# Broadcasting four modulation rows by matmul instead of by DMA, in a decoder step

### Which function is being tuned?

```python
def decoder_layer(x, c, ...):
    mod = (jax.nn.silu(c) @ ada_w + ada_b)[:, None, :]
    shift1, scale1, gate1, shift2, scale2, gate2 = jnp.split(mod, 6, axis=-1)
    h = rmsnorm(x, norm1_g) * (1 + scale1) + shift1
    mix, new_states = token_mixer(h, ...)      # z = h @ w_in, four branches, w_branch, w_out
    x = x + gate1 * mix
    h = rmsnorm(x, norm2_g) * (1 + scale2) + shift2
    f = moe_ffn(h, ...)                        # router, 64 experts of width 256, a shared expert
    x = x + gate2 * f
    return x, new_states
```

### Which lines change?

The rows no longer go through DRAM. A constant `sel8` of 9 x 128 holds ones in its last row and zeros elsewhere; TensorE multiplies it with `mod`, in two float32 matmuls of 512 columns for a row, which puts the prompt's row into all 128 partitions of two PSUM banks, and ScalarE copies each bank into `bc`. Rows 0 to 2 are made right behind the branch that completes them, row 3 behind the router's product. GpSimd's `spread`, with its two DMAs a row, and its wait for all four rows are gone.

```diff
         elif kind == "br":
             n = BR_ORDER.index(j)
             out += [("pr", j, d) for d in range(4)] + [("ada", 5 + 2 * n)] + [("pr", j, d) for d in range(4, KT)]
+            if n < 3:
+                out += [("bc", n, h) for h in range(2)]
...
-    out += ["logit", ("shared_gate", 0), ("shared_up", 0), "slot", ("shared_gate", 1), ("shared_up", 1), "lists"]
+    out += ["logit", ("bc", 3, 0), ("bc", 3, 1), ("shared_gate", 0), ("shared_up", 0), "slot", ("shared_gate", 1), ("shared_up", 1), "lists"]
...
+            g.memset(sel8[:], 0.0)
...
+            g.affine_select(out=sel8[:], in_=sel8[:], compare_op=ALU.not_equal, fill=1.0, base=-NS,
+                            pattern=[[0, P]], channel_multiplier=1)
...
-            def spread(i):
-
-                await_freed(pool, ("ada", 5 + 2 * i))
-                if i == 0:
-                    await_freed(pool, "wsT")
-                if i == 2:
-                    pool.wait_ge(S["g2_rows"], 1)
-                if i in (1, 3):
-                    pool.wait_ge(S["st_stored"], 6 * 16)
-                g.dma_start(h_table[i:i + 1], mod[NS:NC_ROWS, i * D:(i + 1) * D]).then_inc(S["row_out"], 16)
-                pool.wait_ge(S["row_out"], 16 * (i + 1))
-                need(pool, S["rows_spread"], 16 * i)
-                g.dma_start(bc[:, i, :], h_table[i:i + 1, :].to_broadcast([P, D])).then_inc(S["rows_spread"], 16)
-
-            for i in range(4):
-                spread(i)
-            pool.wait_ge(S["rows_spread"], 4 * 16)
...
+            def spread(i):
+
+                for h in range(2):
+                    out = claim(("bc", i, h))
+                    at = i * D + h * BLK
+                    full(mm(out, sel8[:, :], mod[:, at:at + BLK], start=True, stop=True), ("bc", i, h))
...
+                if n < 3:
+                    await_freed(pe, ("ada", 5 + 2 * n))
+                    if n == 2:
+                        pe.wait_ge(S["g2_rows"], 1)
+                    spread(n)
...
             full(last, "logit")
+            await_freed(pe, ("ada", 11))
+            spread(3)
...
+            def spread_out(i):
+
+                for h in range(2):
+                    b = await_full(ac, ("bc", i, h))
+                    if i in (1, 3):
+                        ac.wait_ge(S["st_stored"], 6 * 16)
+                    free(F(bc[:, i, h * BLK:(h + 1) * BLK], b[:, :], ACT.Copy), ("bc", i, h))
...
+                if n:
+                    spread_out(n - 1)
                 for d in range(KT):
                     while_pe_on("win", 8 + 2 * k + d // 4, d // 2 % 2, d % 2)
...
             free(last, "logit")
+            spread_out(3)
...
-            ve.wait_ge(S["rows_spread"], 3 * 16)
+            await_freed(ve, ("bc", 0, 1))
+            await_freed(ve, ("bc", 2, 1))
...
-                ve.wait_ge(S["rows_spread"], 4 * 16)
+                await_freed(ve, ("bc", 3, 1))
```

More of the change, by code:

```diff
@@ L229, in bass_decoder_step @@
         cmean = sb("cmean", [P, P])
+        sel8 = sb("sel8", [NC_ROWS, P])
         rc = sb("rc", [P, 16])
@@ L321, in bass_decoder_step @@
         ada_full = [sem(f"ada_full{s}") for s in range(4)]
-        names = """cnt_ready ld_c ya_ready v_stored row_out rows_spread sh_load ld_mod2 consts tables_zero x2_sq
+        names = """cnt_ready ld_c ya_ready v_stored sh_load ld_mod2 consts tables_zero x2_sq
                    sh_down_load h2_stored up_done down_done shared_done x_xt x_w even_load moe_done
```

### What did one profiled run look like?

One profiled execution on the slowest core, in us unless ns is written; L12 is line 12 of the kernel. 1 busy time (PEld: TensorE's weight loads), 2 busy tenths in 40 slices (PEclk: granted clock), 3 DMA queues, 4 the chain that ended last, 5 costly groups with the idle time before them and its releaser, 6 DMA issues.

```text
span 1021.5 us, 18403 instructions
## 1 busy us (share of the span) xinstructions
PE 925.8 (91%) x6409; PEld 650.2 (64%) x6409; DVE 474.0 (46%) x1210; ACT 278.4 (27%) x493; POOL 178.4 (17%) x179
## 2 busy tenths in 40 slices
PE   2799999999998889999999999999999899899870
PEld 1699999999997886345555555555555455455430
DVE  1556899899967544522332322232222223122117
ACT  3544344434373210012121212221212112121122
POOL 2000000000000001112232222222222122122122
PEclk9899999999999979999999999999999999899895
DMA  9974558879768194679999999999999899899832
GB/s 331 267 241 143 182 177 288 270 257 328 254 236 271 38 375 181 256 267 339 416 396 397 400 411 392 391 398 393 392 376 381 337 364 369 332 365 359 296 78 106
DMA packets 104201, 307.69 MB, mean 301 GB/s; under 512 B 13443, under 2 KB 55555, under 8 KB 79156
## 3 DMA queue, kind: packets, MB, share of 16 engines
q1 hardware_dynamic: 89715, 283.80, 74.0%
q0 software_dynamic: 13936, 21.79, 8.6%
q10 hardware_dynamic: 499, 1.40, 0.4%
HBM read 306.87 MB, written 26.98 MB: 327 GB/s over the span
## 4 chain that ended last, share of the span: by engine, by line
PE 72%; DMA 20%; DVE 5%; ACT 1%; issue 1%; SPq 0%; ACTq 0%; DVEq 0%; POOLq 0%
PE psum L766 25%; DMA wexp<-in_e_up 17%; PE psum L1018 14%; PE psum L1020 8%; PE psum L770 7%; PE psum L1051 5%; PE psum L1046 4%; PE psum L785 2%; PE psum L1021 2%; PE psum L941 2%; DMA bc<-in_norm_g 1%; PE psum L934 1%; PE psum L989 1%; PE psum L969 1%; DVE wexp_r L1421 1%
## 5 line engine op out<-in xcount | busy, mean ns | idle before, releaser
L766 PE MATMUL psum<-xn_r,wexp_r 128*128 128x264 f32 x1024 | 192.4, 288 | 2.2 <-DVE wexp_r L1421 2.2
L1020 PE MATMUL psum<-wexp,mid 128*64 128x256 f32 x720 | 175.1, 386 | 4.6 <-DMA wexp<-in_e_up 4.5
L1021 PE MATMUL psum<-wexp,mid 128*64 128x256 f32 x720 | 175.3, 387 | 0.0
L1018 PE MATMUL psum<-wexp,mid 128*128 128x512 f32 x304 | 149.0, 636 | 18.6 <-DMA wexp<-in_e_up 17.8
L1824 DVE SCALAR_TENSOR_TENSOR hT<-psum,gcol,hT 128x256 f32<-128x256 f32 (+1 forms) x64 | 30.6, 478 | 285.7 <-ACT hT L1332 285.7
L766 PEld LDWEIGHTS psum<-xn_r,wexp_r 128*128 128x128 f32 x1024 | 161.0, 191 | 3.3 <-DVE wexp_r L1421 2.5
L766 PE MATMUL psum<-hT_r,wexp_r 128*128 128x264 f32 x512 | 146.0, 285 | 0.0
L1020 PEld LDWEIGHTS psum<-wexp,mid 128*64 128x64 f32 x720 | 92.7, 137 | 43.4 <-issue 10.4
L1421 DVE TENSOR_TENSOR wexp_r<-wexp,wexp_r 128x1024 fp32r<-128x1024 f32 x88 | 106.3, 1216 | 23.2 <-ACT wexp_r L1185 23.1
L1018 PEld LDWEIGHTS psum<-wexp,mid 128*128 128x128 f32 x304 | 58.7, 203 | 80.0 <-issue 78.8
L1185 ACT ACTIVATE wexp_r<-wexp 128x1024 fp32r<-128x1024 f32 x88 | 92.1, 1053 | 49.5 <-PE psum L766 42.5
(11 more groups left out here) (284 smaller groups left out, 1106.6 us busy)
## 6 DMA issues: line engine op xcount, KB each, us to landing
wexp<-in_e_gate SPq DMA_DIRECT2D x64, 1024.0 KB, 9.7
wexp<-in_e_up SPq DMA_DIRECT2D x64, 1024.0 KB, 22.1
wexp<-in_e_down SPq DMA_DIRECT2D x64, 1024.0 KB, 21.7
wexp<-in_w_in SPq DMA_DIRECT2D x32, 1024.0 KB, 6.1
mid<-in_ada_w SPq DMA_DIRECT2D x8, 2048.0 KB, 9.4
wexp<-in_ada_w SPq DMA_DIRECT2D x4, 2048.0 KB, 20.4
wexp<-in_w_branch SPq DMA_DIRECT2D x8, 1024.0 KB, 5.6
wexp<-in_w_out SPq DMA_DIRECT2D x4, 1024.0 KB, 5.6
```

Of the source, the lines that this page charges most:

```text
L766: last = mm(out, a[x], b[y], start=start and x == y == 0, stop=stop and x == 1)
L1018: last = mm(psum[:, j % 2, :].rearrange("p (a f) -> p a f", a=2), x[:, k, :], w[:, k], start=(k == 0), stop=(k == KT - 1))
L1020: mm(psum[HALF:CAP, j % 2, 0:FE], x[:, k, 0:HALF], w[:, k, 0], start=(k == 0), stop=(k == KT - 1), tile_position=(0, HALF))
L1021: last = mm(psum[0:HALF, j % 2, 0:FE], x[:, k, 0:HALF], w[:, k, 1], start=(k == 0), stop=(k == KT - 1), tile_position=(0, 0))
```

### How fast was the old version?

| what | us |
|---|---|
| median of 3 runs | 1022.89 (1022.13 to 1023.25) |
| profiled execution, its own time | 1023.25 |
| span of its trace | 1021.5 |
| TensorE matmuls busy | 925.8 (91%) |
| VectorE busy | 474.0 (46%) |
| ScalarE busy | 278.4 (27%) |
| GpSimd busy | 178.4 (17%) |
| mean granted TensorE clock, share of full | 0.960 |

### What happened to the run time?

The kernel now needs 0.91% more time.

The changed kernel takes 1030.54 us (median of 6 runs, 1030.35 to 1033.66) against 1022.08 us (6 runs, 1020.9 to 1023.25). The ratio estimated from all runs is 1.0091, with a 95% interval from 1.0076 to 1.0106; the medians alone give 1.0083. The changed kernel is slower by 8.5 us in the medians and by 9.5 us in the two profiled spans (1031.0 against 1021.5); the profiled executions themselves took 1032.84 and 1023.25 us.

The account below looks back on a forecast made before the run. TensorE was taken to set the end where the change acts: 2.6 us for rows 0 to 2 plus 0.9 for row 3 gives 3.5, so 1022.9 + 3.5 = 1026.4 us. Range: 8 times in 10 between 1024.2 and 1028.6.

Parts of the forecast that it names:

- Removing the DMAs gives nothing: GpSimd's broadcast DMAs: off the path, since the rows landed before their readers needed them; nothing credited.
- TensorE sets the pace in the branches: Mixer's branches: TensorE runs without a gap, so the six matmuls of rows 0 to 2 add 2.6 us.
- The rival: Branches and routing: VectorE paces, six matmuls fill lost time, row 3 is absorbed; about 1023.0 us; within 0.2%: chance 0.17.
- 0.43 us for a float32 matmul of 512 columns: Price of each new matmul, from the experts' matmuls of that shape: 3.44 us for eight.
- Row 3 behind the router at the price of full speed, 0.9 us: Between router and shared expert: two matmuls cost 0.9 us if the clock returns at the same moment; 1.7 at 1.2 GHz.
- ScalarE's copies might delay the weight splits: Branches: eight copies fit ScalarE's idle time but precede splits VectorE awaits; possible delay, giving the range's upper half.
- The routed experts start later by the sum: Behind the slot matmuls: the routed experts start later by the added 2.6 + 0.9 = 3.5 us.

### Why was the prediction right in its direction and wrong in its size?

Forecast were 1026.4 us and slower; measured were 1030.54 us against 1022.08. The main cause is TensorE's time for eight float32 matmuls of 512 columns on a chain that TensorE sets: each is two instructions, a row takes 1.91 us at full clock and 3.71 us at half clock, and the stages that hold them grow by 5.97 us (the branches of the mixer, with rows 0 to 2) and 4.20 us (from the router to the slot matmuls, with row 3). With ScalarE's copies taken out and the rows brought by DMA, but the matmuls left in, the kernel was as slow (1031.81 us); with the same matmuls in fp32r, one instruction each, it took 1026.16 us.

- **Removing the DMAs gives nothing: right.** In the kernel before, the DMA that brought the last of rows 0 to 2 was issued at 274.42 us, none of the four took over 7.2 us to land, and VectorE's first read began at 328.21. In the changed kernel GpSimd's store of the normalised tokens only waits longer for VectorE, 303.7 us in place of 44.0, and no stage became shorter by it.
- **TensorE sets the pace in the branches, so that its new matmuls add their full time: right.** The stretch of the branches grew from 121.14 to 127.11 us, 0.24 us more than the three times 1.91 us of the new matmuls. The rival, that VectorE (busy for 29.85 of 30 us) paces it and hides them, is wrong: VectorE, just as busy, did not hold TensorE up. Row 3 was not absorbed by the routing either. VectorE had the routing's selection ready some 0.4 us ahead of the slot matmuls in the kernel before, and some 4.6 us ahead of them in the changed one.
- **0.43 us for a float32 matmul of 512 columns: wrong, and the larger miss.** The figure came from a row of the experts' matmuls, "x8" in 3.44 us. That "x8" counts instructions, and a float32 matmul of this kernel is two of them: eight in the kernel are 16 in the trace. The profile before had it to be seen, since an `ada` of 8 x 4 = 32 matmuls stands there as "x64". So a matmul costs 0.86 us in a dense run by that row, and 0.95 here; rows 0 to 2 were put at 2.6 us and cost 5.97.

  The Trainium skill's page "FP8 and Floating Point Precision", section "TensorE Precision Notes", says that true FP32 takes four passes through the array; the trace agrees: two instructions of 0.43 us, together about four times 512 cycles at 2.4 GHz.
- **Row 3 behind the router at the price of full speed, 0.9 us: wrong twice.** At full clock the row would have taken about 1.9 us, by the first three. The clock stood at 0.50 for the whole of the row, so it took 3.71 us; and the clock did not come back at the same moment. Before, it rose between 370 and 371 us, 11 to 12 us after the router's first matmul; in the changed kernel between 382 and 383 us, 16 to 17 us after it. These windows show it, of the kernel before, of the changed kernel (row 3 itself, then the rise) and of the kernel with row 3 by DMA (the clock is the third number from the end):

```profile
370.00:371.00 1.00, 1.00 (x5) 0.82 (x4) 0.93 (x12) 0.00 (x0) 0.00 (x0) 0.66 0.97 410
```

```profile
374.84:378.55 3.71, 3.71 (x5) 1.16 (x5) 3.12 (x32) 1.02 (x4) 0.00 (x0) 0.50 1.03 433
...
382.00:383.00 1.00, 1.00 (x5) 0.82 (x5) 0.93 (x5) 0.00 (x0) 0.00 (x0) 0.91 1.07 451
```

```profile
376.00:377.00 1.00, 1.00 (x5) 0.77 (x4) 0.99 (x15) 0.14 (x1) 0.00 (x0) 0.61 0.95 401
```

  So the shared expert's matmuls behind it took 9.13 us in place of 8.63, and the stage grew by 4.20 us. With row 3 brought by DMA the stage was back at 17.38 us (17.50 before). With row 3 put where TensorE waits for VectorE ahead of the output product, it cost nothing: from the last `ada` to the router it took 52.91 us, against 53.44 before, and the kernel took 1027.99 us.
- **ScalarE's copies might delay the weight splits: it did not happen.** Without the copies the branches took the same 127.11 us.
- **The routed experts start later by the sum: right.** What lies behind the first expert took 621.59 us, against 621.37.

The stages with new work add 10.17 us, the spans differ by 9.5 and the medians by 8.5. Between these lie falls of the clock behind short waits of TensorE, which came at different places in the profiled executions and moved a stage by 1.5 to 1.7 us; which of them each timed run had is not known. For this reason the timed runs alone do not settle row 3's share: with row 3 by DMA the kernel took 1029.35 us, only 1.2 less than the 1030.54 of the change, where the stage shows 4.2. Why it took 1.4 us more than with row 3 in the gap (1027.99), though from router to slot the two traces are alike (17.38 and 17.11 us), stays open.

What made the clock rise later stays open as well; it went with the row's float32 matmuls. In the two profiled executions that had them behind the router, the change itself and the one without ScalarE's copies, the clock rose 16 to 17 us after the router's first matmul. In the four others it rose 9 to 13 us after it: 11 to 12 before and with row 3 by DMA, 9 to 10 with row 3 in the gap, and just under 13 with the rows in fp32r.

### What carries over to other kernels?

Before moving a DMA's work onto an engine, see which of the two is on the chain: here transfers that landed long before their reader were free, and matmuls on a gapless TensorE were paid in full. Price a matmul from a row of its own type, and divide the row by the matmuls of the source, not by the count of instructions. If such work must go to TensorE, put it where TensorE waits anyway and its clock is high.

### What did the runs show of the hardware?

- A broadcast by a float32 matmul on 9 rows takes no less time than a matmul on 128 of the same 512 columns: 0.95 us, against 0.86 in the experts' dense run on 128 rows. The Trainium skill's page "TensorE: Matmul & The Clock Gate", section "Why this matters for your kernels", says that a single matmul with K = 32 takes the same time as with K = 128; the trace agrees in that 9 rows were no cheaper.
- The same 512 columns in fp32r took 0.33 us a matmul at full clock and 0.58 at half; in float32 0.95 and 1.86. The gain is a factor of 2.9 at full clock. The mixer's dense fp32r run (144 instructions of 264 columns in 17.70 us) gives 0.24 us for 512 columns, an estimate, so alone between other work such a matmul costs more than in a dense run.
